# Gate and up of the feed-forwards as seven block products on normalised x, with partial sums read out of an open PSUM chain

### What is the reference?

```python
def swiglu(x, w_gate, w_up, w_down):
    return (jax.nn.silu(x @ w_gate) * (x @ w_up)) @ w_down

    for layer in range(DEPTH):
        x = x + FFN_RES * swiglu(rms_norm(x, P['ffn_norm1'][layer]), P['ffn1_w_gate'][layer],
                                 P['ffn1_w_up'][layer], P['ffn1_w_down'][layer])
        h = rms_norm(x, P['mix_norm'][layer])
        ...
        x = x + y
        x = x + FFN_RES * swiglu(rms_norm(x, P['ffn_norm2'][layer]), P['ffn2_w_gate'][layer],
                                 P['ffn2_w_up'][layer], P['ffn2_w_down'][layer])
        if layer == N_A_LAYERS - 1:
            kv = (rms_norm(x, P['kv_norm']) @ P['w_kv_shared']).reshape(
                b_, s_, 2, SWA_KV_HEADS, SWA_HEAD_DIM)
            kv_k, kv_v = kv[:, :, 0], kv[:, :, 1]
    y = rms_norm(x, P['final_norm'])
```

### Which lines change?

Each pair of feature tiles (here called a quad, with c its number and i that of the feed-forward) is worked as a 2x2 block product: two feature tiles by two halves of D, times two halves of D by two halves of the columns, in seven block products instead of eight, for gate (m = 0) and for up (m = 1). The moving operands b11, b21, t2, t1, t3, t4, b22 are differences of blocks of x, which is now normalised before, and are made once for each feed-forward with their high and low parts; the weight operands s1 to s4 are sums of weight blocks that VectorE makes in each quad, in place in the landed pieces. Partial sums in the middle of an accumulation chain are copied out by ScalarE (`act_hold`) before the chain goes on in the same bank, and VectorE adds them to others (`dve_block`). VectorE makes the low parts of 8 of 14 weight operands of a quad, GpSimd those of the other 6 and of the two down pieces. The down groups of quad c - 1 stand in twos behind eight of the fourteen products of quad c, in two banks in place of four. Loads, buffers and the entries of the feed-forwards are laid out anew; the new keys and values are stored and loaded again in the fourth stage, since their place is used by the operands. The steps of the down product and the attentions keep their arithmetic. The core of the diff:

```diff
-    def pe_gate_up(pe, i, it, off, h, bank_free=None):
...
-        for k in range(DT):
...
-            xx = sp_hi[:, k, half(h)], sp_lo[:, k, half(h)]
-            mm3(psa[:, 2 * h, 0:HT], tiles(u, k), xx, k == 0, k == DT - 1)
-            last = mm3(psa[:, 2 * h + 1, 0:HT], tiles(u, DT + k), xx, k == 0, k == DT - 1)
-        last.then_inc(gu_mm, 1)
...
+CHAIN = ("a11", "a12", "s2", "s1", "s3", "a22", "s4")
+MOVING = ("b11", "b21", "t2", "t1", "t3", "t4", "b22")
+SUMS = (2, 3, 4, 6)
+STEADY = [(m, j) for m in range(2) for j in range(7)]
+ENTRY = [(0, 0), (1, 0), (0, 1), (1, 1)] + [(0, j) for j in range(2, 7)] + [(1, j) for j in range(2, 7)]
+PRODUCTS = 14
+OPENS = {(j, 0, True, 1) for j in (0, 1, 3)}
+CLOSES = {(j, 3, True, 0) for j in (1, 5, 6)}
+SUMMED, SINGLES = 8, 6
+COMBOS = [(n, k) for n in ("b11", "b21", "t2", "t1", "t3", "t4", "b22") for k in range(4)]
+COMBO_AT = {x: n for n, x in enumerate(COMBOS)}
...
+    def ring(pos):
+        s = pos % 7
+        c = 4096 + 1024 * s if s < 4 else 1024 * (s - 4)
+        return wa[:, c:c + 512], wa[:, c + 512:c + 1024]
+    def factor(m, j):
+        first, second = piece(2 * m), piece(2 * m + 1)
+        return {0: first[:, 0:512], 1: first[:, 512:1024], 2: first[:, 0:512], 3: s1t[:, lot(m, 512)],
+                4: second[:, 0:512], 5: second[:, 512:1024], 6: first[:, 512:1024]}[j]
+    def groups_after(n):
+        first = {1: 0, 3: 2, 4: 4, 6: 6, 8: 8, 10: 10, 11: 12, 13: 14}
+        return [first[n], first[n] + 1] if n in first else []
+    def bank_of(m, j):
+        b = 3 * m + (0, 1, 0, 2, 0, 0, 2)[j]
+        return psa[:, b, 0:HT] if b < 4 else psb[:, b - 4, 0:HT]
+    def pe_product(pe, i, c, pos, it=None):
+        q = QUADS * i + c
+        m, j = order_of(c)[pos]
+        if j in SUMS:
+            pe.wait_ge(wl_v, count(it, SUMMED, SUMMED * q + rank(c, pos) + 1))
+        else:
+            pe.wait_ge(wl_p, count(it, SINGLES, SINGLES * q + rank(c, pos) + 1))
+        if j == 0 and q:
+            if m == 0:
+                pe.wait_ge(silu_done, count(it, 4, 4 * q - 2))
+            else:
+                pe.wait_ge(prod_done, count(it, 4, 4 * q - 1))
+        if j == 1 and q:
+            pe.wait_ge(c_out[m], count(it, 3, 3 * q - 2))
+        if j == 3:
+            if c == 0:
+                pe.wait_ge(n_std, 2 * (SUM_OF[N_FFN[i]] + 1))
+            if q:
+                pe.wait_ge(c_out[m], count(it, 3, 3 * q))
+        if j in (2, 4, 5):
+            pe.wait_ge(r_cp[m], count(it, 3, 3 * q + {2: 1, 4: 2, 5: 3}[j]))
+        if j == 6:
+            pe.wait_ge(c_out[m], count(it, 3, 3 * q + 2))
+        hi, lo = ring(pos)
+        xx = moving[MOVING[j]]
+        for k in range(4):
+            if c == 0:
+                pe.wait_ge(b_lo, 28 * i + COMBO_AT[MOVING[j], k] + 1)
+            for w, v in ((hi, 1), (lo, 0), (hi, 0)):
+                last = nc.tensor.matmul(bank_of(m, j), w[:, lot(k, P)], xx[v][:, k, :], start=(j, k, w is hi, v) in OPENS,
+                                        stop=(j, k, w is hi, v) in CLOSES, skip_group_check=True)
+        last.then_inc(p_mm, 1)
+    def pe_down(pe, i, c, g, d, h, it=None):
+        q = QUADS * i + c
+        pe.wait_ge(x_upd, count(it, GROUPS, OUT_BASE[f"ffn{i}"] + GROUPS * c + g - 1))
+        if g in (0, 1) or d % 4 == 0:
+            pe.wait_ge(act_split, count(it, 4, 4 * q + 3 + h))
+            pe.wait_ge(d_lo, count(it, 2, 2 * q + 1 + d // 4))
+        hi, lo = down_slot(d // 4)
+        for m in range(2):
+            w = lot(2 * (d % 4) + m, P)
+            f = 2 * (c % 2) + m
+            last = mm3(psb[:, 2 + g % 2, 0:HT], (hi[:, w], lo[:, w]), (act_hi[:, f, half(h)], act_lo[:, f, half(h)]), m == 0, m == 1)
+        last.then_inc(out_mm, 1)
+    def pe_quad(pe, i, c, it=None):
+        for n in range(PRODUCTS):
+            pe_product(pe, i, c, n, it)
+            for g in groups_after(n):
+                pe_down(pe, i, c - 1, g, g // 2, g % 2, it)
     def pe_ffn(pe, i, bank_free):
...
+        if i == 0:
+            pe_norm_sum(pe, N_FFN[i], 0)
+        for n in range(PRODUCTS):
+            pe_product(pe, i, 0, n)
+            if n == 0 and i != 2:
...
+                pe_norm_sum(pe, N_FFN[i], 1)
+        with pe.Fori(0, QUAD_LOOPS) as it:
+            for c in (1, 2):
+                pe_quad(pe, i, c, it)
+        for c in (9, 10):
+            pe_quad(pe, i, c)
+        for g, (d, h) in enumerate(ORDER):
+            pe_down(pe, i, QUADS - 1, g, d, h)
+            if i == 3 and g == 11:
+                pe_norm_sum(pe, N_FINAL, 0)
+    def act_hold(act, i, c, m, j, it=None):
+        q = QUADS * i + c
+        act.wait_ge(p_mm, count(it, PRODUCTS, PRODUCTS * q + order_of(c).index((m, j)) + 1))
+        nc.scalar.activation(held[m][{0: 0, 2: 1, 4: 2}[j]], bank_of(m, 0), ACT.Copy).then_inc(r_cp[m], 1)
+    def act_silu(act, i, c, mh, it=None):
+        q = QUADS * i + c
+        if mh == (1, 0):
+            act.wait_ge(p_mm, count(it, PRODUCTS, PRODUCTS * q + order_of(c).index((0, 5)) + 1))
+            src = bank_of(0, 0)
+        else:
+            act.wait_ge(c_out[0], count(it, 3, 3 * q + {(0, 0): 1, (1, 1): 2, (0, 1): 3}[mh]))
+            src = gate[mh]
+        nc.scalar.activation(gate[mh], src, ACT.Silu).then_inc(silu_done, 1)
...
+    def pool_quad(pool, i, c, it=None):
+        pool_factor(pool, i, c, 7, it)
+        pool_down(pool, i, c - 1, 1, it)
+        for pos in (8, 12, 14):
+            pool_factor(pool, i, c, pos, it)
+        pool_down(pool, i, c, 0, it)
+        for pos in (15, 19):
+            pool_factor(pool, i, c, pos, it)
+    def dve_sum(dve, i, c, m, names, it=None):
+        if c == QUADS:
+            return
+        q = QUADS * i + c
+        first, second, s1 = piece(2 * m), piece(2 * m + 1), s1t[:, lot(m, 512)]
+        for name in names:
+            if name == "s1":
+                dve.wait_ge(f_landed[2 * m + 1], count(it, 16, 16 * (q + 1)))
+                x0, x1, op, out = second[:, 0:512], second[:, 512:1024], ALU.add, s1
+            elif name == "s3":
+                dve.wait_ge(f_landed[2 * m], count(it, 16, 16 * (q + 1)))
+                x0, x1, op, out = first[:, 0:512], second[:, 0:512], ALU.subtract, second[:, 0:512]
+            elif name == "s2":
+                dve.wait_ge(s_sum[m], count(it, 4, 4 * q + 1))
+                dve.wait_ge(wl_p, count(it, SINGLES, single_done(i, c, m, 0)))
+                x0, x1, op, out = s1, first[:, 0:512], ALU.subtract, first[:, 0:512]
+            else:
+                dve.wait_ge(s_sum[m], count(it, 4, 4 * q + 3))
+                dve.wait_ge(wl_p, count(it, SINGLES, single_done(i, c, m, 1)))
+                x0, x1, op, out = first[:, 512:1024], first[:, 0:512], ALU.subtract, first[:, 512:1024]
+            nc.vector.tensor_tensor(out, x0, x1, op).then_inc(s_sum[m], 1)
+    def dve_factor(dve, i, c, pos, it=None):
+        if pos >= PRODUCTS:
+            c, pos = c + 1, pos - PRODUCTS
+            if c == QUADS:
+                return
+        q = QUADS * i + c
+        m, j = order_of(c)[pos]
+        dve.wait_ge(f_hi, count(it, PRODUCTS, PRODUCTS * q + pos + 1))
+        hi, lo = ring(pos)
+        nc.vector.tensor_tensor(lo, factor(m, j), hi.bitcast(F32), ALU.subtract).then_inc(wl_v, 1)
+    def dve_block(dve, i, c, m, mh, it=None):
+        q = QUADS * i + c
+        j, kept, copies = {(0, 0): (1, 0, 1), (1, 1): (4, 2, 3), (0, 1): (6, 1, 2)}[mh]
+        dve.wait_ge(p_mm, count(it, PRODUCTS, PRODUCTS * q + order_of(c).index((m, j)) + 1))
+        dve.wait_ge(r_cp[m], count(it, 3, 3 * q + copies))
+        src = bank_of(m, 1 if mh == (0, 0) else 3)
+        nc.vector.tensor_tensor((gate, up)[m][mh], src, held[m][kept], ALU.add).then_inc(c_out[m], 1)
+    def dve_quad(dve, i, c, it=None):
+        low = lambda pos: dve_factor(dve, i, c, pos, it)
+        sums = lambda cc, m, names: dve_sum(dve, i, cc, m, names, it)
+        def outs(n):
+            for g in groups_after(n):
+                dve_out(dve, count(it, GROUPS, OUT_BASE[f"ffn{i}"] + GROUPS * (c - 1) + g + 1), 2 + g % 2, g // 2, g % 2, 0.5)
+        dve_hide(dve, i, c - 1, (0, 1), it)
+        sums(c, 1, ("s1", "s3"))
+        outs(0)
+        dve_block(dve, i, c, 0, (0, 0), it)
+        low(6)
+        outs(1)
+        sums(c, 1, ("s2",))
+        outs(2)
+        outs(3)
+        sums(c, 1, ("s4",))
+        dve_block(dve, i, c, 0, (1, 1), it)
+        low(9)
+        outs(4)
+        low(10)
+        outs(5)
+        dve_block(dve, i, c, 0, (0, 1), it)
+        low(11)
+        outs(6)
+        sums(c + 1, 0, ("s1", "s3"))
+        outs(7)
+        dve_block(dve, i, c, 1, (0, 0), it)
+        low(13)
+        outs(8)
+        sums(c + 1, 0, ("s2",))
+        dve_product(dve, i, c, (0, 0), it)
+        outs(9)
+        dve_hide(dve, i, c, (0, 0), it)
+        outs(10)
+        sums(c + 1, 0, ("s4",))
+        dve_block(dve, i, c, 1, (1, 1), it)
+        dve_product(dve, i, c, (1, 1), it)
+        low(16)
+        outs(11)
```

(212 more changed lines are left out.)

765 lines of the change are left out of this document (411 added, 354 removed).

### What does the profiler show before the change?

One profiled execution on the slowest core, in us unless ns is written; L12 is line 12 of the kernel. 1 busy time (PEld: TensorE's weight loads), 2 busy tenths in 40 slices (PEclk: granted clock), 3 DMA queues, 4 the chain that ended last, 5 costly groups with the idle time before them and its releaser, 6 DMA issues.

```text
span 2689.5 us, 42307 instructions
## 1 busy us (share of the span) xinstructions
PE 2610.2 (97%) x16432; PEld 2424.4 (90%) x16432; DVE 1196.9 (45%) x2408; ACT 774.4 (29%) x1526; POOL 843.4 (31%) x476
## 2 busy tenths in 40 slices
PE   6999999999999999999999999999999999999997
PEld 6999999985667999999999999999954789999997
DVE  6434344663364544344364343435343344434344
ACT  4221222332264322222234222222243223221223
POOL 4332433451010333433334333233311034333432
PEclk9999999998999999999999999999955599999998
DMA  4222223244232132222214222221210212222211
GB/s 152 79 70 70 87 68 94 77 160 139 91 101 65 56 95 71 79 68 87 70 32 137 71 70 75 66 93 47 87 48 0 87 56 88 77 70 70 85 55 39
DMA packets 73069, 210.66 MB, mean 78 GB/s; under 512 B 8336, under 2 KB 22704, under 8 KB 72336
## 3 DMA queue, kind: packets, MB, share of 16 engines
q1 hardware_dynamic: 72976, 209.42, 24.4%
HBM read 191.09 MB, written 18.30 MB: 78 GB/s over the span
## 4 chain that ended last, share of the span: by engine, by line
PE 91%; DVE 4%; issue 2%; ACT 1%; POOL 1%; DMA 1%; SPq 0%; DVEq 0%; ACTq 0%; POOLq 0%
PE psa L330 17%; PE psa L331 17%; PE psa L332 17%; PE psb L330 9%; PE psb L331 9%; PE psb L332 9%; PE psb L1327 2%; PE psa L1302 2%; PE psa L1079 1%; PE psb L1098 1%; DVE split L411 1%; PE psb L952 1%; PE psb L1314 1%; PE psa L921 1%; PE psb L1086 1%
## 5 line engine op out<-in xcount | busy, mean ns | idle before, releaser
L330 PE MATMUL psa<-split,wa 128*128 128x320 f32 (+1 forms) x3120 | 967.3, 310 | 42.8 <-DVE split L411 20.4
L331 PE MATMUL psa<-split,wa 128*128 128x320 f32 (+1 forms) x3104 | 956.7, 308 | 0.0
L332 PE MATMUL psa<-split,wa 128*128 128x320 f32 (+1 forms) x3104 | 956.4, 308 | 0.0
L330 PEld LDWEIGHTS psa<-split,wa 128*128 128x128 f32 x3120 | 587.6, 188 | 48.3 <-DVE split L411 20.4
L317 POOL TENSOR_TENSOR wa<-raw,wa 128x1024 fp32r<-128x1024 f32 x211 | 503.3, 2406 | 378.6 <-ACT wa L309 378.6
L317 POOL TENSOR_TENSOR wb<-raw,wb 128x1024 fp32r<-128x1024 f32 (+1 forms) x99 | 235.0, 2374 | 1191.6 <-ACT wb L309 1191.6
L331 PEld LDWEIGHTS psa<-split,wa 128*128 128x128 f32 x3104 | 583.7, 188 | 1.3 <-issue 0.4
L332 PEld LDWEIGHTS psa<-split,wa 128*128 128x128 f32 x3104 | 583.8, 188 | 0.0
L608 DVE SCALAR_TENSOR_TENSOR xs<-psb,xs 128x320 f32<-128x320 f32 x736 | 349.6, 488 | 275.2 <-PE psb L332 275.2
L330 PE MATMUL psb<-acts,wb 128*128 128x320 f32 x1408 | 435.3, 309 | 1.1 <-DVE xs L608 0.9
L332 PE MATMUL psb<-acts,wb 128*128 128x320 f32 x1408 | 433.0, 308 | 0.0
(11 more groups left out here) (197 smaller groups left out, 2343.4 us busy)
## 6 DMA issues: line engine op xcount, KB each, us to landing
raw<-in_w SPq DMA_DIRECT2D x310, 512.0 KB, 3.9
park<-xs SPq DMA_DIRECT2D x2, 2560.0 KB, 9.0
xs<-park SPq DMA_DIRECT2D x2, 2560.0 KB, 9.1
work<-in_c_latT SPq DMA_DIRECT2D x8, 512.0 KB, 3.7
work<-in_c_lat SPq DMA_DIRECT2D x8, 512.0 KB, 3.6
xs<-in_x SPq DMA_DIRECT2D x2, 1280.0 KB, 8.6
y_out<-xs SPq DMA_DIRECT2D x8, 320.0 KB, 3.1
work<-q_park SPq DMA_DIRECT2D x16, 128.0 KB, 2.4
```

The lines of the kernel that those rows point to most:

```text
L330: nc.tensor.matmul(ps, w[0], xx[1], start=first, stop=False)
L331: nc.tensor.matmul(ps, w[1], xx[0], start=False, stop=False)
L332: return nc.tensor.matmul(ps, w[0], xx[0], start=False, stop=last)
```

### How long did it take before?

| | |
|---|---|
| median of 3 runs | 2693.25 us (2686.8 to 2695.6) |
| profiled execution, span | 2689.5 us |
| TensorE busy | 2610.2 us (97%), 16,432 matmuls |
| VectorE busy | 1196.9 us (45%) |
| GpSimd busy | 843.4 us (31%) |
| ScalarE busy | 774.4 us (29%) |
| HBM traffic | 78 GB/s over the span |
| chain that ended last | TensorE 91%, VectorE 4%, issue 2%, ScalarE 1%, GpSimd 1%, DMA 1% |

### What was predicted before the run?

The prediction took TensorE to bound the kernel where the change acts. From 2693 us it took 154 for matmuls removed and added 35 for stalls in the quads and 84 for the entries: 2658 us, range 2595 to 2725.

### What happened to the run time?

| | before | after |
|---|---|---|
| median of the first comparison | 2692.28 us (4 executions, 2686.8 to 2695.6) | 2668.52 us (4 executions, 2643.24 to 2701.82) |
| span of the profiled execution | 2689.5 us | 2641.5 us |
| TensorE busy, matmuls | 2610.2 us, 16,432 | 2449.6 us, 15,376 |
| VectorE busy | 1196.9 us | 1791.7 us |
| ScalarE busy | 774.4 us | 1053.7 us |

A forecast was written before the change was run, and what follows sets the result against it.

The forecast's parts named there:

- 24 matmuls fewer in each of 44 quads: In the feed-forwards, 24 of 288 matmuls go from each quad: 1,056 matmuls, 154 us, on the path setting the end.
- 0.8 us of stall per quad: In each quad VectorE, busy some 31 of 38.5 us in strict order, stalls TensorE 0.8 us, 35 us in all.
- The entries: At the four feed-forwards' starts TensorE waits for norm and operands: 20, 28, 8 and 28 us, 84 us in all.
- Down and attention stay.: The down products and the attentions were taken as unchanged, with no term in the sum.
- The way to the other side: In each quad, VectorE's waits for GpSimd stall TensorE 2.5 us: 110 us, not 35, giving 2733 us; chance of slower 0.24.

### Why was the prediction right in its figure and wrong in its reasons?

The main cause of the measured 48 us is the granted clock of TensorE in the windowed attention of layer 1. In the two executions compared it was 0.52 of full speed before and 0.80 after, and the same attention matmuls took 193.3 and 139.7 us. Each kernel, executed again, has two levels some 50 us apart, and the comparison had caught the kernel before at its upper and the profiled execution of after at its lower one. At like level the block products gain nothing: the kernel after is 7 to 9 us slower (means 2695.5 against 2688.8 us at the upper level, 2644.6 against 2636.0 at the lower), and with that attention left out of both kernels it is 9 us slower too (2518.6 against 2509.3 us). Each of these differences is small beside the spread of single executions; all three have one sign. All 155 us of matmuls taken away were given back by the entries and ends of the four feed-forwards and by the loop.

The prediction forecast 2658 us, 35 faster, and its range from 2595 to 2725 held the measured median of 2668.5 us; it would have held every execution of either kernel, 2631 to 2705 us. That the figure was near is luck: a cause that it did not have (the clock, 54 us) stands in for costs that it did not have, and the median is the middle between two levels. Point by point, with a pair of feature tiles called a quad, as in the change:

- *24 matmuls fewer in each of 44 quads, 154 us, on the path.* Right. A pair of tiles took 42.2 us for 288 matmuls, 0.1465 us each.
- *0.8 us of stall per quad, 35 us in all.* Right. The quads after the first took 39.4 us for 264 matmuls, where 38.7 was to be had: 0.7 us each, 29 us over 40 of them. VectorE was busy for 29.6 us of a quad, forecast at 31. Of the 0.7 us TensorE waits 0.4 for a down addition of VectorE, which is the wait that was forecast; what takes the other 0.3 us stays open.
- *The entries, 84 us.* Right in mechanism, too small, and wrong in its parts: 102 us. Forecast were 20, 28, 8 and 28 us for the four feed-forwards, measured 33, 20, 28 and 22 us, so two were too low by 13 and 20 us and two too high by 8 and 6. The third was taken to hide behind the projection of keys and values and did not: TensorE waited 11.8 us there, ahead of its first product, until VectorE had read out that projection. The first quads grew by 66.9 us in sum although they have 14 us of matmuls less, so they cost 81 us; the first product of the kernel came 11.2 us later, and that of the third feed-forward 10.0 us later, counted from the end of the feed-forward ahead. With five of seven moving operands not made the first quads fell by 48 us and the kernel by 52.5 us in the traces at like level: making operands while TensorE waits is the larger part of it. The prediction had no term for the clock here either: it was 0.67 to 0.80 of full speed in the first quads of after against 0.92 to 1.00 before, which by an estimate is at most 28 of the 102 us.
- *The step that failed: "Down and attention stay."* Down does not stay. The down groups of the last quad, which no product follows, went from 15.0 to 23.8 us in the second feed-forward, 32 us in all four (8.1, 8.8, 9.9 and 5.4). Before, two weight pieces of the next stage had been split 26 us earlier; now their buffers belong to the feed-forward until its end, so in the first three feed-forwards ScalarE and GpSimd split these two as well just when VectorE needs them for the next norm. That is read from the trace, where TensorE waits 4.1 us at a time behind it; no run changed this order, and the 5.4 us of the fourth, which has no such pieces, stay in part open. Four banks in place of two for these groups ended them 2.8 us earlier and left the time as it was (2694.8 against 2693.8 us), so the bank count, which the prediction had named for the loop, does not set the time.
- *And attention does not stay either*, in time: its work did, its clock did not. The row of the windows of before that shows a clock near half through this attention was on hand and was not weighed.
- *The way to the other side, VectorE's waits for GpSimd stalling each quad by 2.5 us.* The waits are there, but reach TensorE little: 3.8 us over nine quads, where 22 were feared. Low parts of weight operands took 0.68 us alone and 1.9 us where they started beside GpSimd, off the path. The two rows that the wait was read from (1.02 against 0.49 us) are both of operations with their operands in SBUF; what sets such ones apart is whether a GpSimd operation runs when they start. In the kernel after 44 of 132 such products did, and these were the 44 that took longer; of the 176 low parts like the 0.49 us ones none did, and none took over 0.494 us.

The sum of terms so corrected is 155 less 29, 81, 21 and 32 us: 8 us slower, against 9 and 7 us at the two levels. In the two traces that it is taken from, the stages outside the feed-forwards were 5.5 us shorter after, and the whole only 1.7 us longer.

### What carries over to other kernels?

A saving that repeats in a loop is paid for at each entry and each end of it: with four loops of eleven rounds, 3.5 us a round (38.5 us a loop) was used up by some 34 us per loop at its two ends (making operands, handing over buffers, and a clock that was lower there) and by 7 us of slower rounds. Price the first round and the last one for themselves, by the engine that has to prepare them.

Before a change of 2% is put down to its mechanism, line the two traces up stage by stage. If a stage that was not touched differs by as much as the whole, the comparison has measured something else, here the clock; time both kernels often enough to see both levels, or leave that stage out of both.

### What did the runs show of the hardware?

The granted clock of one and the same stretch can settle at either level from execution to execution. In the kernel before it fell 6 us after the scores began and stayed at half for 191 us, into the dense matmuls behind them; in the faster execution of after it held for 85 us and fell where the attention of the running streams begins, for 61 us. Five-microsecond windows around these points, of before and of after:

```profile
1940.00:1945.00 5.00, 4.35 (x36) 4.02 (x35) 1.11 (x5) 0.00 (x0) 0.00 (x0) 1.00 0.00 0
1945.00:1950.00 5.00, 4.66 (x33) 3.36 (x32) 2.77 (x15) 4.82 (x23) 1.21 (x7) 1.00 0.75 209
1950.00:1955.00 5.00, 4.91 (x17) 2.12 (x15) 3.08 (x14) 2.72 (x14) 0.37 (x2) 0.51 0.95 332
```

```profile
1970.00:1975.00 5.00, 3.80 (x19) 2.15 (x19) 4.34 (x13) 3.66 (x14) 2.83 (x4) 1.00 0.33 108
...
2035.00:2040.00 5.00, 2.62 (x22) 2.00 (x20) 2.82 (x11) 1.65 (x8) 0.37 (x2) 0.97 0.00 0
2040.00:2045.00 5.00, 4.39 (x20) 2.67 (x19) 2.55 (x10) 1.91 (x8) 0.74 (x4) 0.50 0.00 0
```

The clock fell behind a window with 4.66 us of 5 busy, in which TensorE had no gap over 0.2 us, and held through one with 3.80 of 5 and a gap of 1.2 us. So in these two traces neither its busy share nor its gaps tell which way it goes. At half clock this attention kept TensorE busy for 191.6 of 197 us and did not come back to full speed within it. What decides the level stays open.

An operation of VectorE with two operands in SBUF that starts while a GpSimd operation runs ends only behind it. Over the kernel the 264 low parts of one form took 674 ns at least, 686 in the middle and 2499 at most. Those over 0.8 us, 118 of them, all started while a GpSimd operation (1.3 to 2.7 us long) ran, and each ended 0.55 us after it. Of the 736 down additions, which have one operand in PSUM, 244 started during a GpSimd operation, and none took longer than 493 ns. The Trainium skill, in "SBUF — State Buffer", section "SBUF: two separate sides", calls the pair of ports that the two engines share an exclusive lock, held for the whole instruction. The trace agrees: 2.67 us for an operation that takes 0.53 us elsewhere, started 0.03 us after one of GpSimd.
